# Value projection by seven half-size products in a fused hybrid-decoder step

## Chip, cores and metric

The kernel runs on one core of one Trainium2 chip (trn2). The metric is device time in microseconds of one execution, as the median of several runs.

## Reference

One decoder layer over 16 meta tokens and 512 prompt tokens plus 8 single-token decode rows. The part that matters here is the input projection and what becomes of its last column block, the attention values `dv`:

```python
h = rms_norm(x, g).astype(x.dtype)
p = h @ w_in                                   # (tokens, 1024) @ (1024, 3080), fp32
mq, mk, mv, mo, mi, mf, dq, dk, dv = jnp.split(p, split_points(), axis=-1)
...
v_rows = dv.reshape(B, T, H_DA, D_V_DA)        # output v_prompt / v_sample
...
a1 = softmax(q1 @ k1.T * scale), a2 = softmax(q2 @ k2.T * scale)   # causal
out = (a1 - lam * a2) @ v_rows
```

Behind it stand an mLSTM in chunked form, the output projection, a router and 32 SwiGLU experts, two per row.

## The kernel before, in words

All five engines run from one list, `ORDER`, that `schedule()` (L97) writes out by hand. Each engine goes through the list and issues its own part of every item, in that order, so an item that waits on an engine holds all later items on that engine. `fillings()` (L224) counts how often each PSUM bank is filled; `before`, `after` and `drained` (L593 to L604) turn these counts into waits: `before` waits until the bank's earlier content was read, `after` until the item has filled it, `drained` until the item's content was read.

The 536 rows are four tiles of 128 prompt rows and one tile of 24 (16 meta and 8 decode rows). For each tile an item `xt` brings normalised, transposed rows into `hT` (1024 features on 128 partitions times 8, by token): ScalarE squares the tile (L1180), GpSimd takes the root (`rsqrt`, L977 and L979), VectorE scales the rows (L1600), TensorE transposes them (L2148, banks `Sa` and `Sb` in turn) and VectorE multiplies by the gain while it copies them to `hT` (`transposed`, L1466). In item `xt` of tile 0 VectorE scales tiles 0 and 1; in item `xt` of tile j it first scales tile j + 1 and then writes tile j to `hT`:

```python
for i in ((0, 1) if j == 0 else (j + 1,) if j + 1 < NTILES else ()):
    dve.wait_ge(rsq, i + 1)
    v.tensor_scalar(hn[i % 2][0:n], X[0:n, i, :], rr[0:n, i:i + 1], ...)
...
transposed(item, tbanks(item), gmix, j)
```

SP's queue loads, in this order: row tiles 0 and 1, the value weights (2 MB), row tiles 2 and 3, the small tile, the query weights, small constants, the key weights. A block of weights has 512 columns and sits in one of three slots; a slot is loaded anew once the last item of its block is done (`block_end`, `load_block`, L674).

The projection goes block by block: `dv`, `dq`, `dk`, `mqk`, `mv`, `mo`. For `dv` the 512 prompt rows are done in four steps `acc` (L2220), one for each row tile: 8 passes over the features, 512 columns each, two records a pass (fp32). ScalarE copies each result to `DVt` (L1224). The other five blocks do the 512 prompt rows by seven products of halves (`prod`, L2235): rows, features and columns are each cut in two, and seven products of sums and differences of the 256-row and 256-column pieces take the place of eight plain ones (the scheme of Strassen and Winograd). `SEVEN` is their order, 1, 5, 2, 3, 6, 7, 4, in banks `a0` and `a1` in turn. Each is 2 x 4 passes of 256 columns. The four sums of the rows, `comb x 1` to `4`, are made once by VectorE (L1638), beside the fourth `acc` step; the four of a block's weights (`comb b 1` to `4`) are made in place in the block's slot, but for the first, which goes to `w_sum` at the head of `SC`. ScalarE copies products 1 and 5 out (L1234), VectorE adds products 2, 3, 6, 7 and 4 (L1580, L1581), the last three with a second addition behind 6 and 7. The 24-row tile of each block is an item `small` (L2252) in bank `t`, copied out by ScalarE. It needs the weights as they were loaded, so the weight sums 2, 3 and 4 come after it.

After `small dv` SP stores the values to the outputs (4 + 3 DMAs, L727 to L733), and after `small dq` it stores the decode rows' queries to `dec_q` (L715), waits for that store and broadcasts them back, 8 rows of which 6 at once (L718). VectorE multiplies cached key pages with them (`decscore`, L1704 and L1705), between the additions of the query and key blocks. Later stages are attention, the mLSTM, the output projection (`wa`, `wo`, L2444), the router and the experts in 17 turns (L2493, L2510), whose weights SP loads as buffers come free (L688).

`SC[:, 0:1024]` is also where ScalarE writes its throw-away squares of the row tiles at the start; `FT` holds the transposed features of `dq`, `dk` and `mqk`, the first of which is written by the first product of `dq`.

Of the kernel before, what the change touches and what calls it, by code (L numbers as in the profile page):

```python
# [77 lines left out]
BANK_OF = {n: "a%d" % (i % 2) for i, n in enumerate(SEVEN)}  # L78
# [18 lines left out]
def schedule():  # L97

    order = [("xt", 0), ("xt", 1)]
    for m in range(NT):  # L100
        order += [("acc", "dv", m)] + ([("xt", m + 2)] if m + 2 < NTILES else [])
        order += [("comb", "x", 1), ("comb", "x", 2), ("comb", "x", 3), ("comb", "x", 4)] if m == 2 else []
    order += [("small", "dv"), ("comb", "dq", 1)]
    score = lambda *rows: [("decscore", b) for b in rows]

    def parts(b, following):
        after = {1: [3], 5: [2], 2: [4]}
        items = {n: [("prod", b, n)] + [("comb", b, t) for t in after.get(n, ())] for n in SEVEN}
        if following:
            items[3] = items[3] + [("comb", following, 1)]  # L110
        return items

# [84 lines left out]
def banks_of(item):  # L197
# [6 lines left out]
    if kind == "prod":  # L204
        return (BANK_OF[item[2]],)
# [49 lines left out]
def build(nc, x_prompt, x_sample, cache_k, cache_v, state_C, state_n, state_m, page_table, meta_tokens,  # L255
# [7 lines left out]
    with ctx:  # L263
# [101 lines left out]

        def rows_half(i, j):

            return quarter(hT, j, i)
# [6 lines left out]
        def right_of(b, n):  # L375

            w = blkslot[BLOCKS.index(b) % 3]
            return {1: quarter(w, 0, 0), 2: quarter(w, 1, 0), 3: quarter(w, 1, 1), 4: quarter(w, 1, 0), 5: w_sum,
# [15 lines left out]
        def product_of(b, n):  # L394

            src = PS[BANK_OF[n]]
# [258 lines left out]
        def _(sp):  # L655
# [52 lines left out]
            for item in ORDER:  # L708
                kind = item[0]
                if kind in ("prod", "small") and item == block_end(item[1])[0] and PROJ.index(item[1]) + 3 < len(BLOCKS):  # L710
                    load_block(PROJ.index(item[1]) + 3)
                if kind == "small":
# [12 lines left out]
                    elif item[1] == "dv":  # L725
                        for i in range(NT):
                            sp.dma_start(v_prompt[0, 0, NMETA + 128 * i:NMETA + 128 * (i + 1)]  # L727
                                         .rearrange("t h d -> t (h d)"), DVt[:, i, :]).then_inc(v_out, 16)
                        sp.dma_start(v_prompt[0, 0, 0:NMETA].rearrange("t h d -> t (h d)"),
                                     DVt[0:NMETA, T4, :]).then_inc(v_out, 16)  # L730
                        sp.dma_start(v_sample[0, :, 0].rearrange("t h d -> t (h d)"),
                                     DVt[SX:NX, T4, :]).then_inc(v_out, 16)
                        sp.dma_start(DVt[S0:N4, T4, :], DVt[SX:NX, T4, :]).then_inc(v_out, 16)  # L733
# [430 lines left out]
        def _(act):  # L1164
# [27 lines left out]
            for item in ORDER:  # L1192
# [22 lines left out]
                elif kind == "acc":  # L1215
                    b, m = item[1:]
                    if (b, m) == ("dv", 3):
# [7 lines left out]
                elif kind == "prod":  # L1225
                    b, n = item[1:]
                    if n in (1, 5):
                        after(act, item, BANK_OF[n])
# [5 lines left out]
                        copy(result(b, 1, j), product_of(b, n), factor(b, j)).then_inc(freed[BANK_OF[n]], 1)  # L1234
# [206 lines left out]
        def _(dve):  # L1441
# [149 lines left out]
            for item in ORDER:  # L1591
# [23 lines left out]
                elif kind == "comb":  # L1615
                    b, n = item[1:]
                    if b == "x":
                        for j in range(NT):
                            drained(dve, ("xt", j), banks_of(("xt", j))[0])
                        dst, one, other = {1: (x_sum[1], rows_half(1, 0), rows_half(1, 1)), 2: (x_sum[2], x_sum[1], rows_half(0, 0)),  # L1620
                                           3: (x_sum[3], rows_half(0, 0), rows_half(1, 0)),
                                           4: (x_sum[4], rows_half(0, 1), x_sum[2])}[n]
                    else:
                        w = blkslot[BLOCKS.index(b) % 3]
                        if n == 1:
# [6 lines left out]
                        else:  # L1632
                            after(dve, ("prod", b, 1 if n == 2 else 2), "a0")
                        dst, one, other = {1: (w_sum, quarter(w, 0, 1), quarter(w, 0, 0)),
                                           3: (quarter(w, 0, 1), quarter(w, 1, 1), quarter(w, 0, 1)),
                                           2: (quarter(w, 0, 0), quarter(w, 1, 1), w_sum),
# [3 lines left out]
                elif kind == "prod" and item[2] in (2, 3, 6, 7, 4):  # L1640
                    b, n = item[1:]
                    r = BANK_OF[n]
                    after(dve, item, r)
                    part = product_of(b, n)
                    if n == 2:
                        drained(dve, ("prod", b, 1), BANK_OF[1])
                        add(result(b, 0, 0), part, factor(b, 0), result(b, 1, 0)).then_inc(freed[r], 1)
                    elif n == 3:
                        drained(dve, ("prod", b, 5), BANK_OF[5])
                        add(result(b, 0, 1), part, factor(b, 1), result(b, 1, 1)).then_inc(freed[r], 1)  # L1650
                    else:
                        if n == 6:
                            drained(dve, ("prod", b, 3), BANK_OF[3])
# [483 lines left out]
        def _(pe):  # L2137
# [54 lines left out]
            for item in ORDER:  # L2192
# [443 lines left out]
```

## Time and profile before

| | us |
|---|---|
| median of 3 runs | 635.32 (634.58 to 639.99) |
| the profiled execution, its own time | 636.5 |
| span of its profile | 634.7 |
| TensorE busy in the span | 577.9 (91%) |
| VectorE busy | 301.0 (47%) |
| ScalarE busy | 141.5 (22%) |
| GpSimd busy | 124.4 (20%) |

The span is what the trace covers; 1.8 us of the execution's own time lie around it. Matmuls are pipelined, so a busy TensorE isn't TensorE at its peak. The mean granted clock of TensorE is 0.965 of 2.4 GHz.

### The profile page before, as it was taken

The page shows a single profiled execution, that of the slowest core. Times are in us where ns is not written, and L with a number is a line of the kernel's source. Part 1 is how long each engine was busy: PE and PEld are TensorE (multiplying, and loading weights), DVE is VectorE, ACT ScalarE, POOL GpSimd, SP SyncE. Part 2 cuts the span into 40 slices and gives each one's busy share as a digit, 9 for nine tenths or more (in the row PEclk, how much of TensorE's full clock was granted, in tenths as well). Part 3 has the DMA queues.
Part 4 walks back from the last instruction along what each step waited for, and adds up shares of the span by engine and source line. Part 5 has one row for each costly group of instructions (what it writes and reads, how often), then busy time and mean ns, then how long its engine had stood idle before and what let it go on. Part 6 is the DMA issues. An engine that isn't in the chain of part 4 may idle for free.

```text
span 634.7 us, 9615 instructions
## 1 busy us (share of the span) xinstructions
PE 577.9 (91%) x3597; PEld 369.0 (58%) x3597; DVE 301.0 (47%) x662; ACT 141.5 (22%) x420; POOL 124.4 (20%) x205
## 2 busy tenths in 40 slices
PE   4999989889999899998999948999999996999795
PEld 2548768667657678664556635655555552555432
DVE  2352878745456545447767689132112311112056
ACT  3202051322335435332231111101101100101012
POOL 2443312203302001110222110111421120210023
PEclk9999999989899999999999967999999997999998
DMA  8647652713600301507499868999999999999994
GB/s 287 202 135 239 193 177 68 234 35 88 246 1 2 134 16 56 205 1 212 125 416 349 315 249 345 419 418 417 400 418 420 421 422 419 423 417 421 418 393 156
DMA packets 55114, 163.64 MB, mean 258 GB/s; under 512 B 15253, under 2 KB 23574, under 8 KB 42394
## 3 DMA queue, kind: packets, MB, share of 16 engines
q1 hardware_dynamic: 45290, 145.77, 59.6%
q0 software_dynamic: 7552, 17.19, 8.2%
q8 instruction: 30, 0.49, 0.3%
q10 hardware_dynamic: 2224, 0.04, 0.2%
q14 instruction: 18, 0.15, 0.1%
HBM read 148.71 MB, written 23.24 MB: 271 GB/s over the span
## 4 chain that ended last, share of the span: by engine, by line
PE 75%; DMA 12%; DVE 8%; ACT 3%; issue 2%; POOL 0%; SPq 0%; DVEq 0%; ACTq 0%; POOLq 0%
PE bank L2235 20%; PE scores L2510 8%; PE bank L2444 8%; PE bank_t L2493 7%; PE bank_p L2493 6%; DMA WS<-in_w_down_e 5%; DMA XHT<-in_w_down_e 5%; PE bank L2220 5%; PE scores L2329 2%; PE bank_p L2357 2%; DMA WS<-in_w_in 2%; PE bank L2483 2%; PE bank_t L2252 1%; PE bank_t L2391 1%; PE scores L2579 1%
## 5 line engine op out<-in xcount | busy, mean ns | idle before, releaser
L1089 POOL DMA_INDIRECT out_rows<-MVA,slot_ids x15 | 15.1, 1008 | 153.6 <-DVE MVA L2022 150.9
L2235 PE MATMUL bank<-more_places,WS 128*128 128x256 f32 x192 | 44.8, 391 | 0.0
L2493 PE MATMUL bank_p<-WS,XHT 128*64 128x256 f32 x256 | 43.3, 381 | 1.4 <-DMA XHT<-in_w_up_e 1.2
L2235 PEld LDWEIGHTS bank<-more_places,WS 128*128 128x128 f32 x192 | 37.1, 196 | 5.6 <-issue 0.3
L2493 PE MATMUL bank_t<-WS,XHT 128*64 128x256 f32 x224 | 39.4, 381 | 0.2 <-DVE XHT L2005 0.2
L977 POOL TENSOR_SCALAR rr<-ss 128x1 f32<-128x1 f32 (+3 forms) x25 | 7.2, 289 | 151.8 <-ACT XHT L1373 59.9
L2022 DVE COPY MVA<-scores 128x512 f32<-128x512 f32 x16 | 11.1, 691 | 50.5 <-PE scores L2510 50.5
L2493 PEld LDWEIGHTS bank_p<-WS,XHT 128*64 128x64 f32 x256 | 26.7, 137 | 13.7 <-DMA XHT<-in_w_up_e 1.7
L2235 PE MATMUL bank<-XHT,WS 128*128 128x256 f32 x144 | 34.2, 392 | 0.3 <-PE bank_t L2183 0.3
L2510 PE MATMUL scores<-WS,FT 128*64 128x512 f32 x72 | 28.2, 678 | 6.0 <-DMA WS<-in_w_down_e 6.0
L2100 DVE TENSOR_TENSOR MVA<-DVt,bank_p 128x256 f32<-128x256 f32 x9 | 3.8, 420 | 59.4 <-ACT DVt L1414 59.4
L2220 PE MATMUL bank<-WS,XHT 128*128 128x512 f32 x64 | 30.0, 623 | 1.9 <-DMA WS<-in_w_in 1.9
L2235 PEld LDWEIGHTS bank<-XHT,WS 128*128 128x128 f32 x144 | 28.0, 197 | 5.9 <-issue 2.0
L2493 PEld LDWEIGHTS bank_t<-WS,XHT 128*64 128x64 f32 x224 | 23.9, 137 | 11.2 <-issue 0.3
L2235 PE MATMUL bank<-WS,more_places 128*128 128x256 f32 x128 | 29.2, 381 | 0.4 <-PE bank_p L2183 0.4
L2444 PE MATMUL bank<-WS,FT 128*128 128x512 f32 x64 | 29.4, 602 | 0.2 <-DVE XHT L1824 0.2
L1182 ACT ACTIVATE MVA<-scores 128x512 f32<-128x512 f32 x18 | 10.6, 597 | 84.6 <-PE scores L2510 84.6
L2493 PE MATMUL bank_p<-XHT 128*64 128x256 f32 x160 | 28.7, 381 | 0.0
L2444 PE MATMUL bank<-WS,XHT 128*128 128x512 f32 x64 | 28.7, 594 | 0.0
L2493 PE MATMUL bank_t<-XHT 128*64 128x256 f32 x160 | 28.6, 381 | 0.0
L2100 DVE TENSOR_TENSOR MVA<-DVt,bank_t 128x256 f32<-128x256 f32 x8 | 3.4, 421 | 52.1 <-ACT DVt L1414 52.1
L1638 DVE TENSOR_TENSOR WS<-WS 128x1024 f32<-128x1024 f32 x20 | 24.4, 1221 | 6.4 <-PE bank_t L2252 3.8
(484 smaller groups left out, 1154.0 us busy)
## 6 DMA issues: line engine op xcount, KB each, us to landing
WS<-in_w_gate_e SPq DMA_DIRECT2D x16, 1024.0 KB, 20.9
WS<-in_w_up_e SPq DMA_DIRECT2D x14, 1024.0 KB, 19.8
WS<-in_w_down_e SPq DMA_DIRECT2D x14, 1024.0 KB, 28.1
WS<-in_w_in SPq DMA_DIRECT2D x6, 2048.0 KB, 11.9
XHT<-in_w_up_e SPq DMA_DIRECT2D x10, 1024.0 KB, 21.8
XHT<-in_w_down_e SPq DMA_DIRECT2D x9, 1024.0 KB, 27.3
XHT<-in_w_gate_e SPq DMA_DIRECT2D x8, 1024.0 KB, 29.1
FT<-in_w_up_e SPq DMA_DIRECT2D x6, 1024.0 KB, 19.2
```

Source lines behind the costliest of these rows:

```text
L1089: pool.indirect_dma_start(end_rows if i in ENDING else out_rows, bass.IndirectOffsetOnAxis(ap=slot_ids[:, c, 1:2].bitcast(u32), axis=0), Y ...
L1182: return act.activation(dst, src, ACT.Copy, scale=scale)
L1638: v.tensor_tensor(dst, one, other, ALU.add if (b, n) == ("x", 1) else ALU.subtract).then_inc(combined, 1)
L2022: v.tensor_copy(YO[s][:, 512:1024], Sps[:, 0, 512:1024]).then_inc(y1, 1)
L2220: mm = pe.matmul(PS[r][:, :], hT[:, k, 128 * m:128 * (m + 1)], blkslot[0][:, k, :], start=(k == 0), stop=(k == KC - 1))
L2235: mm = pe.matmul(PS[r][:, 256 * t:256 * t + 256], one, other, start=(k == 0), stop=(k == KC // 2 - 1))
L2329: mm = pe.matmul(Sps[0:n, m, a:last], dqT[r, h, c0:c0 + n], dkT[r, h, a:last], start=True, stop=True)
L2357: mm = pe.matmul(PS["p"][0:n, 0:DV], AT[:, i, 0:n], DVt[:, i, DV * h:DV * (h + 1)], start=False, stop=(i == j))
L2444: mm = pe.matmul(PS[b][0:n, :], rows[:, k, col(j):col(j) + n], blkslot[(6 + half) % 3][:, first + k, :], start=(k == 0), stop=(k == 3))
L2483: mm = pe.transpose(bank[k // 4][:, 128 * (k % 4):128 * (k % 4) + 128], src[:, k:D:KC], ident[:, :])
L2493: mm = pe.matmul(gu[64 * u:64 * u + 64, DE * g:DE * g + DE], rows[:, k, 64 * u:64 * u + 64], weights[kind, u][:, k, :], start=(k == 0), st ...
L2510: mm = pe.matmul(Sps[64 * u:64 * u + 64, 0, 512 * half:512 * half + 512], act_t[:, f, 64 * u:64 * u + 64], weights["down", u][:, f, 512 * ...
```

## The change

The four `acc` steps are replaced by seven products. The items of the value block are written into the order by hand: products 1 and 2 between the turns of the row tiles, then the 24-row product, then products 5, 3, 6, 7, 4, with the sums of rows and weights between them. The value block has a bank order of its own (`FIRST_SEVEN`, `bank_of`). Its first weight sum goes to `FT`. Products that read row sums now wait for the sums' own counts. The seven value stores move on SP from behind `small dv` to the block's last item, ahead of the next weight load. The diff, without lines that only exchange `BANK_OF[n]` for `bank_of(b, n)`:

```diff
+FIRST_SEVEN = (1, 2, 5, 3, 6, 7, 4)
+def bank_of(b, n):
+    return "a%d" % ((FIRST_SEVEN if b == "dv" else SEVEN).index(n) % 2)
...
 def schedule():
-    order = [("xt", 0), ("xt", 1)]
-    for m in range(NT):
-        order += [("acc", "dv", m)] + ([("xt", m + 2)] if m + 2 < NTILES else [])
-        order += [("comb", "x", 1), ("comb", "x", 2), ("comb", "x", 3), ("comb", "x", 4)] if m == 2 else []
-    order += [("small", "dv"), ("comb", "dq", 1)]
...
     def parts(b, following):
         after = {1: [3], 5: [2], 2: [4]}
...
+    d = parts("dv", "dq")
+    order = [("xt", 0), ("xt", 1), ("comb", "dv", 1), d[1][0], ("xt", 2), d[2][0], ("xt", 3), ("xt", 4)]
+    order += [("comb", "x", 1), ("small", "dv"), ("comb", "dv", 3), ("comb", "x", 2)] + d[5] + d[2][1:]
+    order += [("comb", "x", 4)] + d[3][:1] + [("comb", "x", 3)] + d[6] + d[7] + d[4] + d[3][1:]
...
+        first_w_sum = FT[:, 0:1024].rearrange("p (k n) -> p k n", n=256)
...
+            if b == "dv":
+                return DVt[:, 2 * i:2 * i + 2, 256 * j:256 * j + 256]
...
@@ sync: the value stores, and then the next weight load @@
+                if item == block_end("dv")[0]:
+                    drained(sp, *block_end("dv"))
+                    drained(sp, ("small", "dv"), "t")
+                    for i in range(NT):
+                        sp.dma_start(v_prompt[0, 0, NMETA + 128 * i:NMETA + 128 * (i + 1)]
+                                     .rearrange("t h d -> t (h d)"), DVt[:, i, :]).then_inc(v_out, 16)
...
                 if kind in ("prod", "small") and item == block_end(item[1])[0] and PROJ.index(item[1]) + 3 < len(BLOCKS):
                     load_block(PROJ.index(item[1]) + 3)
...
-                    elif item[1] == "dv":
-                        for i in range(NT):
-                            sp.dma_start(v_prompt[0, 0, NMETA + 128 * i:NMETA + 128 * (i + 1)]
-                                         .rearrange("t h d -> t (h d)"), DVt[:, i, :]).then_inc(v_out, 16)
...
@@ scalar @@
-                elif kind == "acc":
-                    b, m = item[1:]
-                    if (b, m) == ("dv", 3):
+                elif kind == "prod":
+                    b, n = item[1:]
+                    if (b, n) == ("dv", 3):
                         g = w_in[0].rearrange("(p k) n -> p k n", k=KC)[:, :, W_COLS["gates"]:W_COLS["gates"] + 8]
...
-                    after(act, item, "a%d" % (m % 2))
-                    src = PS["a%d" % (m % 2)]
-                    copy(DVt[:, m, :], src[:, :]).then_inc(freed["a%d" % (m % 2)], 1)
...
@@ vector @@
+                        if n == 2:
+                            dve.wait_ge(combined, COMBINED["comb", "x", 1])
...
+                        w_one = first_w_sum if b == "dv" else w_sum
...
@@ vector, item decsel @@
+                    drained(dve, *block_end("dv"))
...
@@ tensor @@
-                elif kind == "acc":
-                    b, m = item[1:]
-                    r = "a%d" % (m % 2)
-                    if m == 0:
-                        pe.wait_ge(block_in[0], 16)
-                    before(pe, item, r)
-                    drained(pe, ("xt", m), banks_of(("xt", m))[0])
-                    for k in range(KC):
-                        mm = pe.matmul(PS[r][:, :], hT[:, k, 128 * m:128 * (m + 1)], blkslot[0][:, k, :],
-                                       start=(k == 0), stop=(k == KC - 1))
-                    mm.then_inc(filled[r], 1)
                 elif kind == "prod":
...
-                        pe.wait_ge(combined, COMBINED[{5: ("comb", b, 1), 3: ("comb", "x", 4), 6: ("comb", b, 2),
-                                                       7: ("comb", b, 3), 4: ("comb", b, 4)}[n]])
+                        needs = {5: (b, 1), 3: ("x", 4), 6: (b, 2), 7: (b, 3), 4: (b, 4)}[n]
+                        pe.wait_ge(combined, max(COMBINED[("comb",) + needs], COMBINED["comb", "x", {5: 1, 6: 2, 7: 3}.get(n, 1)]))
                     before(pe, item, r)
+                    if b == "dv":
+                        for j in (0, 1) if n in (1, 2) else range(NT):
+                            drained(pe, ("xt", j), banks_of(("xt", j))[0])
+                        if n == 1:
+                            pe.wait_ge(block_in[0], 16)
...
@@ tensor, item pv @@
-                        drained(pe, ("acc", "dv", 3), "a1")
+                        drained(pe, *block_end("dv"))
```

## Rows read from the trace of the kernel before

**Rows 1.** The page's chain that ended last, shares of the span by engine
```profile
PE 75%; DMA 12%; DVE 8%; ACT 3%; issue 2%; POOL 0%; SPq 0%; DVEq 0%; ACTq 0%; POOLq 0%
```

**Rows 2.** The same chain in order of time: start us, us, what
```profile
13.10 8.77 PE bank L2220 x16
...
22.75 6.87 PE bank L2220 x16
29.62 0.88 PE scores L2148 x8
...
38.35 7.06 PE bank L2220 x16
45.42 1.92 PE bank_t L2252 x64
48.62 1.95 PE bank_t L2252 x64
...
54.57 20.92 PE bank L2235 x96
```

**Rows 3.** Timeline, 14 to 19 us: start, us, engine, line, what [idle before <-releaser]
```profile
14.34 1.06 ACT L1180 ACTIVATE WS<-XHT 128x1024 f32<-128x1024 f32 x1 [7.52 <-DMA XHT<-in_x_prompt]
...
16.50 0.75 DVE L1600 TENSOR_SCALAR XHT<-XHT,rr 128x1024 f32<-128x1024 f32 x1 [5.61 <-POOL rr L979]
...
17.17 1.28 DVE L1466 TENSOR_TENSOR XHT<-scores,gmix 128x512 f32<-128x512 f32 x2
```

**Rows 4.** Timeline of VectorE, 23 to 46 us
```profile
23.99 0.73 DVE L1600 TENSOR_SCALAR XHT<-XHT,rr 24x1024 f32<-24x1024 f32 x1
...
38.39 0.42 DVE L1466 TENSOR_TENSOR XHT<-scores,gmix 128x96 f32<-128x96 f32 x2 [6.57 <-PE scores L2148]
...
40.58 1.23 DVE L1638 TENSOR_TENSOR more_places<-XHT 128x1024 f32<-128x1024 f32 x1
...
44.35 1.23 DVE L1638 TENSOR_TENSOR more_places<-XHT,more_places 128x1024 f32<-128x1024 f32 x1
```

**Rows 5.** TensorE's waits (total, times, longest); chain pieces; a window (clock third from the end)
```profile
PE bank L2235 <- ACT MO L1182: 2.6, 1, 2.6
PE bank_p L2276 <- ACT XHT L1319: 2.0, 2, 1.8
...
126.70 4.70 PE bank L2235 x16
...
136.24 5.19 PE bank L2235 x16
...
221.89 3.72 PE bank L2235 x16
...
126.50:127.00 0.50, 0.50 (x3) 0.41 (x3) 0.00 (x0) 0.50 (x5) 0.00 (x0) 0.50 0.00 0
```

**Rows 6.** Timeline of SP's queue and VectorE, 47 to 70 us; the page's row of a DMA issue
```profile
47.36 0.55 SPq L681 DMA_DIRECT2D WS<-in_w_in  x1
...
48.50 2.27 SPq L727 DMA_DIRECT2D out<-DVt  x4
...
52.66 0.50 SPq L715 DMA_DIRECT2D dec_q<-XHT  x1
...
60.20 1.76 SPq L718 DMA_DIRECT2D MVA<-dec_q  x4
...
67.08 0.69 DVE L1704 TENSOR_TENSOR MO<-MO,MVA 128x512 f32<-128x512 f32 x1
...
69.72 0.68 DVE L1581 SCALAR_TENSOR_TENSOR FT<-bank,FT 128x512 f32<-128x512 f32 x1
...
MVA<-dec_q SPq DMA_DIRECT2D x7, 256.0 KB, 4.0
```

**Rows 7.** Waits of TensorE and of SP's queue, 310 us to the end
```profile
PE scores L2510 <- DMA WS<-in_w_down_e: 6.4, 2, 6.0
...
SPq L688 <- PE bank L2444: 6.4, 1, 6.4
```

More of the change, by code:

```diff
@@ L77 @@
 SEVEN = (1, 5, 2, 3, 6, 7, 4)
-BANK_OF = {n: "a%d" % (i % 2) for i, n in enumerate(SEVEN)}
+FIRST_SEVEN = (1, 2, 5, 3, 6, 7, 4)
+def bank_of(b, n):
+    return "a%d" % ((FIRST_SEVEN if b == "dv" else SEVEN).index(n) % 2)
 UNITS = [(j, h) for j in (4, 0, 1, 2, 3) for h in range(H)]
@@ L97, in schedule @@
 def schedule():
-    order = [("xt", 0), ("xt", 1)]
-    for m in range(NT):
-        order += [("acc", "dv", m)] + ([("xt", m + 2)] if m + 2 < NTILES else [])
-        order += [("comb", "x", 1), ("comb", "x", 2), ("comb", "x", 3), ("comb", "x", 4)] if m == 2 else []
-    order += [("small", "dv"), ("comb", "dq", 1)]
-    score = lambda *rows: [("decscore", b) for b in rows]
     def parts(b, following):
@@ L111, in parts @@
         return items
+    d = parts("dv", "dq")
+    order = [("xt", 0), ("xt", 1), ("comb", "dv", 1), d[1][0], ("xt", 2), d[2][0], ("xt", 3), ("xt", 4)]
+    order += [("comb", "x", 1), ("small", "dv"), ("comb", "dv", 3), ("comb", "x", 2)] + d[5] + d[2][1:]
+    order += [("comb", "x", 4)] + d[3][:1] + [("comb", "x", 3)] + d[6] + d[7] + d[4] + d[3][1:]
+    score = lambda *rows: [("decscore", b) for b in rows]
     q, k = parts("dq", "dk"), parts("dk", "mqk")
@@ L204, in banks_of @@
     if kind == "prod":
-        return (BANK_OF[item[2]],)
+        return (bank_of(*item[1:]),)
     if kind in ("wo", "wa"):
@@ L377, in right_of @@
             w = blkslot[BLOCKS.index(b) % 3]
-            return {1: quarter(w, 0, 0), 2: quarter(w, 1, 0), 3: quarter(w, 1, 1), 4: quarter(w, 1, 0), 5: w_sum,
+            return {1: quarter(w, 0, 0), 2: quarter(w, 1, 0), 3: quarter(w, 1, 1), 4: quarter(w, 1, 0), 5: first_w_sum if b == "dv" else w_sum,
                     6: quarter(w, 0, 0), 7: quarter(w, 0, 1)}[n]
@@ L394, in product_of @@
         def product_of(b, n):
-            src = PS[BANK_OF[n]]
+            src = PS[bank_of(b, n)]
             if b == "mv":
@@ L709, in _ @@
                 kind = item[0]
+                if item == block_end("dv")[0]:
[4 more added lines that the diff above has]
+                                     .rearrange("t h d -> t (h d)"), DVt[:, i, :]).then_inc(v_out, 16)
+                    sp.dma_start(v_prompt[0, 0, 0:NMETA].rearrange("t h d -> t (h d)"),
+                                 DVt[0:NMETA, T4, :]).then_inc(v_out, 16)
+                    sp.dma_start(v_sample[0, :, 0].rearrange("t h d -> t (h d)"),
+                                 DVt[SX:NX, T4, :]).then_inc(v_out, 16)
+                    sp.dma_start(DVt[S0:N4, T4, :], DVt[SX:NX, T4, :]).then_inc(v_out, 16)
                 if kind in ("prod", "small") and item == block_end(item[1])[0] and PROJ.index(item[1]) + 3 < len(BLOCKS):
@@ L1221, in _ @@
                         act.dma_start(wg[:, :, 32:32 + H], g[:, :, H:2 * H]).then_inc(wg_in, 16)
-                    after(act, item, "a%d" % (m % 2))
-                    src = PS["a%d" % (m % 2)]
-                    copy(DVt[:, m, :], src[:, :]).then_inc(freed["a%d" % (m % 2)], 1)
-                elif kind == "prod":
-                    b, n = item[1:]
                     if n in (1, 5):
-                        after(act, item, BANK_OF[n])
+                        after(act, item, bank_of(b, n))
                         if (b, n) == ("mv", 1):
@@ L1632, in _ @@
                         else:
-                            after(dve, ("prod", b, 1 if n == 2 else 2), "a0")
-                        dst, one, other = {1: (w_sum, quarter(w, 0, 1), quarter(w, 0, 0)),
+                            after(dve, ("prod", b, 1 if n == 2 else 2), bank_of(b, 1 if n == 2 else 2))
+                        dst, one, other = {1: (w_one, quarter(w, 0, 1), quarter(w, 0, 0)),
                                            3: (quarter(w, 0, 1), quarter(w, 1, 1), quarter(w, 0, 1)),
-                                           2: (quarter(w, 0, 0), quarter(w, 1, 1), w_sum),
+                                           2: (quarter(w, 0, 0), quarter(w, 1, 1), w_one),
                                            4: (quarter(w, 1, 0), quarter(w, 1, 0), quarter(w, 0, 0))}[n]
@@ L1641, in _ @@
                     b, n = item[1:]
-                    r = BANK_OF[n]
+                    r = bank_of(b, n)
                     after(dve, item, r)
@@ L1652, in _ @@
                         if n == 6:
-                            drained(dve, ("prod", b, 3), BANK_OF[3])
+                            drained(dve, ("prod", b, 3), bank_of(b, 3))
                         kept = result(b, 1, 0)
```

13 lines of the change are left out of this document (4 added, 9 removed).

## Prediction

> **What bounds the kernel now.** I read the chain that ended last first. TensorE holds 75% of it and DMA 12% [rows 1], so what moves a TensorE step in time moves the end, unless a later stage waits for something that doesn't move with it. Next I read the pieces of that chain in order of time between 13 and 51 us, where the value projection stands [rows 2]. The reader is to see four pieces of 16 matmul records (8.77, twice 6.87, 7.06 us; the third, at 30.50, is like the second and not shown), a turn of a row tile between each two, the 24-row product of the value block at 45.42, and the query block's 24-row product at 48.62. That last start is my mark: from there on the program is the same, so what the change does to the time is how far the mark moves, plus what it does to the queues behind. Between 13.10 and the mark TensorE waits only 1.28 us (45.42 + 1.92 to 48.62). Then I read the timeline of the other engines in the same stretch, for what a product needs that a 128-row step did not need [rows 3, 4].
>
> **The change part by part.** All is worked out in the profiled execution (span 634.7, its time 636.5; 1.8 us lie outside the span, and it lies 1.2 over the median of 635.32). Differences are carried to the median as they are. A measurement of this kernel tells about 1%, 6.4 us, from no change. Hand-overs between engines of about a tenth are left out on both sides.
>
> *Removed:* 4 steps of 8 passes of 512 columns, 8.77 + 2 x 6.87 + 7.06 = 29.57 us [rows 2]. *Added:* 7 products of 16 records of 256 columns. The query block's six in one piece take 20.92, so 3.49 each [rows 2]; 7 make 24.4. On matmul work alone this is a gain of 5.1, before the clock is counted. It isn't the answer, as the products don't need the same things.
>
> *The start.* The first 128-row step needs row tile 0 and the weights; it waits for the weights and starts at 13.10 [rows 2]. Product 1 needs tiles 0 and 1. VectorE turns tile 1 into the transposed rows only at 17.17, until 18.45, though TensorE had transposed it long before, because its queue first scales tile 2, which waits 5.61 us for the root of that tile, and tile 2 lands only at 14.34, behind the 2 MB of value weights on the same DMA queue [rows 3]. The change leaves this order alone. So TensorE starts at 18.45 instead of 13.10: 5.35 us lost at once. The sums of the weights (one VectorE subtraction at 18.45) are needed only for product 5 and cost nothing here.
>
> *Product 1's clock.* TensorE has idled before it, as it had before the 8.77 step, which is 1.9 longer than its like [rows 2]. The trace doesn't show a product at this place. From below it is 3.49 (full clock), from above 6.98 (all at half). Products that began just when the granted clock had fallen to 0.50, the 1.2 GHz level, took 4.70 and 5.19 [rows 5]; I take 5.2, as the one at 136.24 began at the fall, and this one begins before any rise.
>
> *The walk from there.* Product 1 ends at 18.45 + 5.2 = 23.65. The turn of tile 2 takes 0.88 [rows 2]: 24.53. Product 2 needs nothing new: 28.02. Now VectorE's order counts. It must add product 2 (0.68, as the sum at 69.72 [rows 6]): 28.70; scale tile 4 (0.73): 29.43; turn tile 3 (1.28, as tile 1 [rows 3]): 30.71; then it comes to tile 4, and from there to its first sum of the rows took 40.58 - 38.39 = 2.19 before [rows 4]: 32.90. In this stretch TensorE transposes tiles 3 and 4 and runs the 24-row product, with short pauses, and is done by about 33.1. The first row sum ends at 32.90 + 1.23 = 34.13 [rows 4], and product 5 runs to 37.62. Product 3 needs the fourth row combination, and VectorE does it sixth: first row sum, a weight difference, the second row sum, two weight differences, then it. Its steps follow each other at (44.35 - 40.58)/3 = 1.26 [rows 4], so it ends at 32.90 + 5 x 1.26 + 1.23 = 40.41. TensorE stands from 37.62 to 40.41: 2.8 us. Before, all these row combinations lay beside the fourth 128-row step and cost nothing; that cover is what the change takes away. Product 3 ends at 43.90. The third row combination waits behind product 3's sum on VectorE (43.90 + 0.68 + 1.23 = 45.81), but product 7 needs it only at 47.39, so that wait is hidden. Products 6, 7 and 4 add 10.47: 54.37. The query block's 24-row product follows at once, since its bank has long been free, so the old wait of 1.28 is gone.
>
> The mark moves from 48.62 to 54.37: **+5.75 us**. By parts: start +5.35, products 5.2 + 6 x 3.49 - 29.57 = -3.43, waits the rest.
>
> *The pause ahead of product 3.* Does the clock hold over 2.8 us? The rows say both. A pause of 1.8 in a stretch with little work ahead of it (the wait of L2276 [rows 5]) was followed by 0.50 and a product of 4.70; a pause of 2.6 (the wait on MO [rows 5]) by one of 3.72 at 221.89, so at full clock. Here three shorter pauses stand within the 10 us before, as in the first case. I take the fall as the likelier, at 4.70 - 3.49 = 1.2 to 5.19 - 3.49 = 1.7, so +1.5. The Trainium skill (TensorE: Matmul & The Clock Gate, "A second HAM failure mode: psum-queue depth-cycling") has it that TensorE that idles briefly between groups of matmuls which take turns on banks swings between its two clock levels; the piece at 126.70 agrees with it, the one at 221.89 doesn't. By that rule the sum is 7.2, without it 5.75.
>
> *The stores.* Seven value stores and the next weight load change places on SP's queue and move from the 24-row product to the end of product 4; SP's query store stands behind both. Before: load issued at 47.36, stores from 48.50, query store at 52.66, its receipt at 60.20, and only then the broadcasts [rows 6]. Their first use on VectorE, at 67.08, comes 18.46 after the mark and was not waiting for them. After, with T for the new mark: product 4 summed at T + 0.7, seven stores (52.66 - 48.50 = 4.16) to T + 4.9, load 0.55, query store at T + 5.4. The receipt comes 7.5 after the query store (T + 12.9) if the distance to it counts, or 12.8 after the load (T + 17.7) if the load does; the broadcast lands 4.0 later [rows 6]: T + 16.9 to T + 21.7, against a need at T + 18.46. So it is between 1.5 early and 3.2 late. VectorE then holds the sum of the query block's product 6 (69.72 to 70.40), for whose bank its seventh product waits, which starts at 54.57 + 5 x 3.49 = 72.0: 1.6 us of cover [rows 2, 6]. The price is thus 0 to 1.6 us; I take 0, since most of the span between the ends is covered.
>
> *At nothing:* the copies of products 1 and 5 on ScalarE (idle here), the sums on VectorE after product 6 (the next need is far), the first weight sum's place in the feature tile (free until the query block writes), the changed wait at the decode selection (over 100 us later).
>
> *Later stages.* Expert weights are the next bound: TensorE waits 6.4 us for them in one group, but SP issues the first of them on waits for TensorE's own steps (6.4 us on the output projection's bank) [rows 7]. They move with the mark, so I expect nothing given back.
>
> Sum: 5.75 + 1.5 = 7.2. Span 634.7 + 7.2 = 641.9, and for the median 635.3 + 7.2 = **642.5 us**.
>
> **Rivals.**
> 1. *The clock holds through the pause.* All else as above: 635.3 + 5.75 = 641.1. For it: the product at 221.89 after 2.6; against it: the thin stretch before.
> 2. *The broadcasts come late.* For it: the query store's receipt took 7.5 us before, with the load five microseconds ahead of it; now the load is directly ahead. Against it: the stores are mostly done when the load starts. Price 1.6: 642.5 + 1.6 = 644.1. The Trainium skill (DMA: Bandwidth & Descriptors, "Queues, rings and completion order") says that a ring's descriptors are taken in order and that a completion is signalled only after all earlier writes of that engine have landed; the receipt at 60.20 agrees, and by that rule this rival is the outcome.
> 3. *VectorE keeps ahead (faster).* One mechanism: if tile 1 were turned before the weights land and the row combinations stood ready, TensorE would never wait on VectorE: 13.10 as start, products 26.14 for 29.57, and the 1.28 wait gone: -4.7, so 630.6. It decides where tile 1 is turned: below 13.10 it wins, at 18.45 it loses. Against it stand [rows 3], since nothing there is touched.
> 4. *The delay is hidden.* If expert loads did start by other things than TensorE, its 6.4 us wait for them would swallow most of the delay: about 637. Against it stand [rows 7].
>
> **How the numbers follow.** Forecast 45%, rival 1 27%, rival 2 13%, rival 4 10%, rival 3 5%. Product 1's bounds move each of them by -1.7 to +1.8. Slower by over 1% means above 641.7: most of the forecast (38), a third of rival 1 (10), rival 2 (13): 61%. Faster: rival 3, less a little: 4%. The rest, 35%, within 1%. The range goes down past rival 1 with a fast product 1 (639.4) into rival 4's side, to 638.5, and up to rival 2 with a slow product 1: 645.5.
>
> **What would show it.** Right: TensorE's first product near 18.5, after VectorE's turn of tile 1; product 1 near 5 us; a pause of about 2.8 ahead of product 3, ended by VectorE; the query block's 24-row product near 54 to 56 without a wait before it. Wrong: a start near 13; no pause; VectorE waiting on DMA ahead of its first cache score; or a mark that moved while the span did not, with less waiting for expert weights.

## The result, and the profile after

| | before | after |
|---|---|---|
| median, us | 634.99 (634.58 to 639.99, 4 runs) | 644.85 (642.62 to 647.07, 4 runs) |
| the profiled execution, its own time | 636.5 | 642.62 |
| span of its profile | 634.7 | 640.9 |

The ratio, which is one of means, is 1.0137 (95% interval 1.0075 to 1.0199): the change makes the kernel slower, by 4.8 to 12.6 us. The median of after lies inside the range of the prediction, 2.35 us above the predicted 642.5. The two traces are 6.2 apart in span, less than the medians (9.9): the profiled execution of after is the lowest of its four runs, and that of before lies 1.5 above its median. The three other runs of after have no trace.

The page's chain that ended last, shares by engine, of after:

```profile
PE 72%; DMA 11%; DVE 10%; ACT 3%; issue 2%; POOL 0%; SPq 0%; DVEq 0%; ACTq 0%; POOLq 0%
```

Beside [rows 1], TensorE lost three points of the chain and VectorE won two. Where, the pieces of that chain in order of time say (start us, us, what):

```profile
16.24 0.75 DVE XHT L1607
17.00 1.21 DVE XHT L1473 x2
...
18.30 5.70 PE bank L2240 x16
...
33.06 1.24 DVE more_places L1648
...
39.35 1.24 DVE more_places L1648
...
40.63 14.08 PE bank L2240 x64
54.72 1.88 PE bank_t L2257 x64
```

In [rows 2] TensorE's pieces followed one another from 13.10 on. Now VectorE stands in the chain twice: up to 18.30, where it scales tile 2 and then turns tile 1, and from 28.37 to 40.59, where it ends with six steps at L1648, of which the first and the last are shown. The last line is the mark, the query block's 24-row product: 54.72 for 48.62, so +6.10. (In TensorE's timeline, where neighbouring records overlap a little, it starts at 54.65; the marks of the runs below are read there, and their gains are against 54.65.) The span moved by 6.2, so nearly all of the loss in this execution lies ahead of the mark.

TensorE's own timeline in the stretch (in brackets the idle time before, and who ended it):

```profile
18.30 5.70 PE L2240 MATMUL bank<-WS,XHT 128*128 128x256 f32 x16 [6.86 <-DVE XHT L1473]
...
31.43 2.56 PE L2257 MATMUL bank_t<-WS,XHT 128*24 128x128 f32 x64 [0.61 <-DVE XHT L1473]
34.34 4.54 PE L2240 MATMUL bank<-FT,more_places 128*128 128x256 f32 x16 [0.34 <-DVE more_places L1648]
40.63 10.63 PE L2240 MATMUL bank<-WS,more_places 128*128 128x256 f32 x48 [1.76 <-DVE more_places L1648]
```

The pause ahead of product 3 (the first of the three in the last line) is there and VectorE ends it. But it is 1.76 long, not 2.8, because product 5 before it is long, 4.54 for 3.49. The 24-row product is long too (2.56; it takes 1.95 elsewhere), but product 5 waited for VectorE's row sum anyway. The windows of a microsecond show the clock (granted clock third from the end):

```profile
32.00:33.00 1.00, 1.00 (x40) 1.00 (x34) 0.90 (x4) 0.00 (x0) 1.00 (x1) 0.81 1.05 410
...
35.00:36.00 1.00, 1.00 (x4) 0.82 (x3) 0.97 (x2) 0.15 (x1) 0.70 (x2) 0.50 0.31 53
36.00:37.00 1.00, 1.00 (x6) 0.87 (x6) 0.96 (x2) 0.00 (x0) 0.69 (x2) 0.99 0.67 229
...
41.00:42.00 1.00, 1.00 (x6) 0.90 (x5) 0.00 (x0) 0.00 (x0) 0.55 (x4) 1.00 0.55 16
```

The clock fell to 0.50 (1.2 GHz) between 32 and 33, in the 24-row product, behind two short pauses (0.55 ahead of tile 4's turn and 0.61 behind it), and was back at 36; product 3 ran at 2.4 GHz. So it fell earlier than I forecast.

The value stores, now ahead of the weight load on SP's queue, and what the decode scores wait for, on SP and then on VectorE:

```profile
59.21 0.57 SPq L691 DMA_DIRECT2D WS<-in_w_in  x1
59.83 0.55 SPq L736 DMA_DIRECT2D dec_q<-XHT  x1
68.12 2.44 SPq L739 DMA_DIRECT2D MVA<-dec_q  x5
```

```profile
71.86 1.21 DVE L1648 TENSOR_TENSOR WS<-WS 128x1024 f32<-128x1024 f32 x1
73.10 0.69 DVE L1714 TENSOR_TENSOR MO<-MO,MVA 128x512 f32<-128x512 f32 x1
```

The query store's receipt lets the broadcasts go at 68.12, 8.3 us behind the store (7.5 in [rows 6]). The first cache score starts at 73.10, right behind VectorE's weight sum and not behind a DMA: 18.45 after the mark in the timeline, 18.46 in before. At the far end TensorE's wait for expert weights is as long as it was (6.4 in [rows 7]):

```profile
PE scores L2515 <- DMA WS<-in_w_down_e: 6.1, 2, 5.7
```

### The profile page after: what moved, and what is told of

It reads as the page before. It is cut to its first block, busy times and chain, and to the rows that moved or that the text cites. A ratio compares the mean times of both kernels' runs of the same rounds, so it can differ in the third digit from the quotient of the medians.

```text
span 640.9 us, 9746 instructions
## 1 busy us (share of the span) xinstructions
PE 576.8 (90%) x3645; PEld 380.0 (59%) x3645; DVE 310.7 (48%) x673; ACT 140.4 (22%) x418; POOL 125.7 (20%) x205
## 4 chain that ended last, share of the span: by engine, by line
PE 72%; DMA 11%; DVE 10%; ACT 3%; issue 2%; POOL 0%; SPq 0%; DVEq 0%; ACTq 0%; POOLq 0%
PE bank L2240 24%; PE scores L2515 8%; PE bank L2449 8%; PE bank_t L2498 7%; PE bank_p L2498 6%; DMA WS<-in_w_down_e 5%; DMA XHT<-in_w_down_e 5%; PE scores L2334 2%; DMA XHT<-in_x_prompt 2%; PE bank_p L2362 2%; PE bank L2488 2%; PE bank_t L2257 1%; PE bank_t L2396 1%; PE bank_p L2359 1%; PE scores L2584 1%
## 5 line engine op out<-in xcount | busy, mean ns | idle before, releaser
L2240 PE MATMUL bank<-WS,XHT 128*128 128x256 f32 x144 | 36.6, 412 | 9.4 <-DVE XHT L1473 6.9
L2498 PE MATMUL bank_p<-WS,XHT 128*64 128x256 f32 x256 | 43.3, 381 | 1.5 <-DMA XHT<-in_w_up_e 1.2
L2240 PE MATMUL bank<-WS,more_places 128*128 128x256 f32 x176 | 39.9, 381 | 2.2 <-DVE more_places L1648 1.8
L2240 PEld LDWEIGHTS bank<-WS,XHT 128*128 128x128 f32 x144 | 29.3, 208 | 15.2 <-issue 8.0
L2240 PEld LDWEIGHTS bank<-WS,more_places 128*128 128x128 f32 x176 | 32.7, 190 | 7.6 <-DVE more_places L1648 2.2
L2449 PE MATMUL bank<-WS,XHT 128*128 128x512 f32 x64 | 28.7, 594 | 0.0
```

Source lines behind the costliest of these rows:

```text
L2240: mm = pe.matmul(PS[r][:, 256 * t:256 * t + 256], one, other, start=(k == 0), stop=(k == KC // 2 - 1))
L2449: mm = pe.matmul(PS[b][0:n, :], rows[:, k, col(j):col(j) + n], blkslot[(6 + half) % 3][:, first + k, :], start=(k == 0), stop=(k == 3))
L2498: mm = pe.matmul(gu[64 * u:64 * u + 64, DE * g:DE * g + DE], rows[:, k, 64 * u:64 * u + 64], weights[kind, u][:, k, :], start=(k == 0), st ...
```

## The experiments

Ratios are of means, to runs of the kernel before on the same chip. Nothing of the computation is left out in any of them; the unit-matrix products in some are extra work on TensorE whose result a later product or step overwrites. Each run has one trace, so what is read from a single timeline holds for one execution. My theory: the start (VectorE's order of scaling and turning) and the place of the row sums in VectorE's list cost the 6 us, and the clock adds to it. The rivals: the stores, the clock alone, or the seven products themselves.

**e1: tile 1 is turned before tile 2 is scaled** (VectorE, item `xt`, on the kernel after).

```diff
+                    if j == 1:
+                        transposed(item, tbanks(item), gmix, j)
                     for i in ((0, 1) if j == 0 else (j + 1,) if j + 1 < NTILES else ()):
...
-                    transposed(item, tbanks(item), gmix, j)
+                    if j != 1:
+                        transposed(item, tbanks(item), gmix, j)
```

> Undoes one wait of the changed kernel: VectorE writes tile 1 to the transposed rows before it scales tile 2, so product 1 no longer stands behind tile 2's load and root. If VectorE's queue sets the start: product 1 starts at the landing of the value weights, about 13.1 us instead of 18.3, all later steps of the block come 5.2 earlier, the query block's 24-row product starts near 49.5 instead of 54.7, and the time falls by about 5 us, to nearly that of the kernel before. If the cost lies in the products or in the stores instead, product 1 starts earlier and the time falls by under 2 us.

Measured: 638.58 us, ratio 1.0031 (1.0000 to 1.0061). TensorE's timeline of e1:

```profile
12.96 3.69 PE L2243 MATMUL bank<-WS,XHT 128*128 128x256 f32 x16 [1.51 <-DMA WS<-in_w_in]
...
24.82 2.95 PE L2260 MATMUL bank_t<-WS,XHT 128*24 128x128 f32 x64 [0.61 <-DVE XHT L1473]
29.28 5.26 PE L2243 MATMUL bank<-FT,more_places 128*128 128x256 f32 x16 [1.51 <-DVE more_places L1651]
35.58 10.63 PE L2243 MATMUL bank<-WS,more_places 128*128 128x256 f32 x48 [1.04 <-DVE more_places L1651]
...
49.59 1.95 PE L2260 MATMUL bank_t<-WS,XHT 128*24 128x128 f32 x64
```

Product 1 now waits for the weights, as the first 128-row step did, and the mark comes at 49.59 for 54.65: 5.1 of the 6.0 us are VectorE's order of two steps at the start. The time fell too: the intervals of e1 and after do not overlap. Product 1 took 3.69 there for 5.70. With its start 5.34 earlier, it ends 7.35 earlier, but the first row sum comes only 5.1 earlier. VectorE's timeline of e1 has the wait that surfaces:

```profile
26.35 0.15 DVE L1618 CAST pfl<-pidx 128x1 f32<-128x1 int32 x1 [1.68 <-POOLq L1025]
```

In the item of tile 4 VectorE also works out page numbers, from constants that GpSimd makes behind the roots of the row tiles. In before and after VectorE came there later and did not wait. The clock's fall at the 24-row product and the pause ahead of product 3 stayed.

**e2: the row sums 1, 2 and 4 stand ahead of the weight sums** in the written order (kernel after otherwise).

```diff
-    order += [("comb", "x", 1), ("small", "dv"), ("comb", "dv", 3), ("comb", "x", 2)] + d[5] + d[2][1:]
-    order += [("comb", "x", 4)] + d[3][:1] + [("comb", "x", 3)] + d[6] + d[7] + d[4] + d[3][1:]
+    order += [("comb", "x", 1), ("small", "dv"), ("comb", "x", 2)] + d[5][:1] + [("comb", "x", 4), ("comb", "dv", 3), ("comb", "dv", 2)]
+    order += d[3][:1] + [("comb", "x", 3)] + d[2][1:] + d[6] + d[7] + d[4] + d[3][1:]
```

> Changes only the order of sums on VectorE: the row sums 1, 2 and 4 first, then the weight sums. If the pause of 1.8 us ahead of product 3 is VectorE's order, it goes, and the query block's 24-row product starts 1.8 us earlier, near 52.9, with the time 1 to 2 us lower; the fall of the clock at the 24-row product stays. If the pause is only where another wait surfaces (weights, banks), product 6 or 7 waits instead and the mark stays at 54.7.

Measured: 643.34 us, ratio 1.0113 (1.0065 to 1.0161). TensorE's timeline of e2:

```profile
34.02 4.27 PE L2240 MATMUL bank<-FT,more_places 128*128 128x256 f32 x16
38.13 10.52 PE L2240 MATMUL bank<-WS,more_places 128*128 128x256 f32 x48
...
52.03 1.95 PE L2257 MATMUL bank_t<-WS,XHT 128*24 128x128 f32 x64
```

Product 3 starts at 38.13 without a pause, and the mark is 2.6 earlier than in after. So the pause is the row sum's place in VectorE's list. It was 1.76 of the 2.6; the rest is shorter waits and products ahead of it, product 1 (5.24 for 5.70) among them. In the time 2.6 us can't be told from nothing here: the interval holds the ratio of after.

**e3: SP loads the next weights ahead of the value stores**, as the kernel before did. The two lines that call `load_block` stand before the stores:

```diff
+                if kind in ("prod", "small") and item == block_end(item[1])[0] and PROJ.index(item[1]) + 3 < len(BLOCKS):
+                    load_block(PROJ.index(item[1]) + 3)
                 if item == block_end("dv")[0]:
                     drained(sp, *block_end("dv"))
...
-                if kind in ("prod", "small") and item == block_end(item[1])[0] and PROJ.index(item[1]) + 3 < len(BLOCKS):
-                    load_block(PROJ.index(item[1]) + 3)
```

> Exchanges two things on SP's queue alone: the next weight load is issued ahead of the seven value stores. If the stores cost nothing (the forecast's view), the time stays within 1 us and VectorE's first cache score stays at 73.1. If the late broadcasts of the queries cost time, the receipt of the query store comes 3 us or more earlier than 68.1 and the score, and with it the later products, come earlier too.

Measured: 643.11 us, ratio 1.0097 (1.0065 to 1.0129). SP's queue of e3:

```profile
56.83 0.55 SPq L691 DMA_DIRECT2D WS<-in_w_in  x1
...
61.77 0.46 SPq L736 DMA_DIRECT2D dec_q<-XHT  x1
68.93 2.24 SPq L739 DMA_DIRECT2D MVA<-dec_q  x5
```

The receipt takes 7.2 us from the store here and 8.3 in after, so standing directly behind the load costs the store about 1 us. VectorE's first cache score comes at 75.13, 18.46 behind this kernel's mark of 56.67, so that microsecond reaches nobody: the stores cost nothing in either order. What this trace shows besides is the clock's fall where I had forecast it. TensorE's timeline of e3, then its windows:

```profile
34.92 3.72 PE L2240 MATMUL bank<-FT,more_places 128*128 128x256 f32 x16 [0.96 <-DVE more_places L1648]
41.22 12.07 PE L2240 MATMUL bank<-WS,more_places 128*128 128x256 f32 x48 [2.58 <-DVE more_places L1648]
...
56.67 1.95 PE L2257 MATMUL bank_t<-WS,XHT 128*24 128x128 f32 x64
```

```profile
38.00:40.00 2.00, 0.64 (x3) 0.21 (x2) 1.93 (x3) 0.60 (x1) 1.66 (x4) 1.00 0.62 195
...
42.00:44.00 2.00, 2.00 (x7) 1.55 (x6) 0.00 (x0) 0.00 (x0) 1.12 (x7) 0.50 0.00 0
```

The 24-row product and product 5 ran at full clock (3.72), the pause was 2.58, and product 3 began at 0.50: three products take 12.07 for 10.63, so +1.44.

**e4 and e8: unit-matrix products ahead of product 1**, 20 of them in e4 and 29 in e8 (kernel after otherwise), so that TensorE doesn't idle before it.

```diff
                     before(pe, item, r)
+                    if (b, n) == ("dv", 1):
+                        for _ in range(20):
+                            pe.matmul(PS[r][:, 0:128], ident[:, :], ident[:, :], start=True, stop=True)
```

> Adds 20 products of the unit matrix with itself on TensorE ahead of product 1, into the bank that product 1 then overwrites; nothing else. If product 1's 5.7 us is the clock alone, the granted clock is at 1.00 when product 1 starts, product 1 takes about 3.6 us, and everything after comes 2.1 us earlier, time down by about 2 us. If its length comes from somewhere else (operands, the bank), it stays at 5 us or more.

> As the run with 20 unit products, which ended 2.2 us before product 1 and left it at 5.4 us; now 29, to end just ahead of it. If product 1's length is the clock alone, the granted clock is 1.00 through product 1, it takes 3.5 to 3.7 us, and the mark comes 1.5 to 2 us earlier than 54.7. If not, it stays above 5.

Measured: e4 642.59 us, ratio 1.0074 (1.0039 to 1.0109); e8 643.05 us, ratio 1.0105 (1.0075 to 1.0135). In e4 they ended at 16.1, TensorE idled 2.17 us, the granted clock fell to 0.50 as product 1 began, and product 1 still took 5.38, so e4 did not decide it. In e8 they reach up to product 1. TensorE's timeline of e8:

```profile
18.78 3.62 PE L2243 MATMUL bank<-WS,XHT 128*128 128x256 f32 x16
...
39.30 12.31 PE L2243 MATMUL bank<-WS,more_places 128*128 128x256 f32 x48 [2.25 <-DVE more_places L1648]
...
55.00 1.95 PE L2260 MATMUL bank_t<-WS,XHT 128*24 128x128 f32 x64
```

With no idle ahead of it, half a microsecond later, product 1 takes 3.62: its 5.70 was the clock (granted 0.50 from its start to 22 in after, 1.00 in e8). But the mark gained nothing, though product 3 started 1.3 earlier. In this execution the clock fell at the 24-row product (3.04) and again at product 3 (12.31 for three products).

**e7: eight unit-matrix products in the small gaps** around tile 4's turn, the 24-row product and product 5 (3, 3 and 2; kernel after otherwise), so that the clock doesn't fall there.

```diff
+                    if j == T4:
+                        before(pe, ("prod", "dv", 5), "a0")
+                        for _ in range(3):
+                            pe.matmul(PS["a0"][:, 0:128], ident[:, :], ident[:, :], start=True, stop=True)
                     pe.wait_ge(hn_ready, j + 1)
                     transpose_rows(hn[j % 2], item, j)
...
```

> Adds to the changed kernel 3 products of the unit matrix ahead of tile 4's turn, 3 ahead of the 24-row product and 2 ahead of product 5, into a bank that product 5 overwrites; nothing else. If the fall of the clock between 31 and 37 us is due to TensorE's short pauses there, it goes: the 24-row product takes 1.95 instead of 2.56, product 5 3.5 instead of 4.5, and the mark comes up to 1 us earlier (the pause ahead of product 3, set by VectorE, takes back what product 5 gains). If the fall has another cause, both stay long.

Measured: 644.61 us, ratio 1.0131 (1.0093 to 1.0169). TensorE's timeline of e7:

```profile
33.80 3.72 PE L2247 MATMUL bank<-FT,more_places 128*128 128x256 f32 x16
40.10 10.63 PE L2247 MATMUL bank<-WS,more_places 128*128 128x256 f32 x48 [2.58 <-DVE more_places L1648]
...
54.11 1.95 PE L2266 MATMUL bank_t<-WS,XHT 128*24 128x128 f32 x64
```

Product 5 is 0.8 shorter, the pause behind it 0.8 longer, and product 3 starts when VectorE's row sum ends. So the fall at the 24-row product, which the trace of after shows, costs next to nothing. That the filling prevented the fall isn't shown: e3 had none there either, without it. The same 2.58 us of pause as in e3 was followed here by full clock.

**e5: both orders mended.** e1's edit, and row tiles, row sums and weight sums in another order (VectorE also waits for the 24-row product ahead of the weight sums that overwrite its operands):

```diff
-    order = [("xt", 0), ("xt", 1), ("comb", "dv", 1), d[1][0], ("xt", 2), d[2][0], ("xt", 3), ("xt", 4)]
-    order += [("comb", "x", 1), ("small", "dv"), ("comb", "dv", 3), ("comb", "x", 2)] + d[5] + d[2][1:]
-    order += [("comb", "x", 4)] + d[3][:1] + [("comb", "x", 3)] + d[6] + d[7] + d[4] + d[3][1:]
+    order = [("xt", 0), ("xt", 1), ("comb", "dv", 1), d[1][0], ("xt", 2), ("xt", 3), ("comb", "x", 1), d[2][0], ("xt", 4)]
+    order += [("comb", "x", 2)] + d[5][:1] + [("small", "dv"), ("comb", "x", 4), ("comb", "dv", 2)] + d[3][:1]
+    order += [("comb", "x", 3), ("comb", "dv", 3)] + d[6] + d[2][1:] + d[7] + d[4] + d[3][1:]
```

> VectorE turns tile 1 first, and the block's items are put in another order: tile 3 is turned and row sum 1 made before product 2 is added, product 5 stands ahead of the 24-row product, row sum 4 and weight sum 2 ahead of product 3's addition. If VectorE's queue is the whole cost of the change, TensorE never waits for it: start at 13.0, five or six products at 3.5 and one between 3.5 and 5.2, turns 2.9, the 24-row product 2.0, so the query block's 24-row product starts between 42.5 and 44.5 and the time is 4 to 6 us below the kernel before. If the products of halves cost something else (banks, operands), the mark stays above 47 and the time within 1 us of the kernel before.

Measured: 635.36 us, ratio 0.9992 (0.9963 to 1.0022), span of its profile 631.5. The slowdown is gone, and no gain over the kernel before can be told: the 4 to 6 us that I expected did not come. The mark is at 45.3, 0.8 later than the latest I had expected.

**e6: e1's edit in the kernel before**, as a control.

> The same exchange on VectorE (tile 1 turned before tile 2 is scaled) in the kernel before. If the exchange helps only because product 1 needs tile 1, it does nothing here, where the first step needs tile 0 alone: mark at 48.6, time within 1 us. If it helps by itself (an earlier VectorE), the time falls here too, by 3 us or more.

Measured: 637.12 us, ratio 1.0010 (0.9975 to 1.0044). TensorE's timeline of e6:

```profile
46.59 1.95 PE L2255 MATMUL bank_t<-WS,XHT 128*24 128x128 f32 x64 [1.32 <-ACT DVt L1182]
```

In the time, turning tile 1 first is worth nothing where a step needs one tile. The mark missed: 46.59 for an expected 48.6, because the first step starts 0.4 earlier and takes 7.13 for 8.77. That step needs tile 0 alone, so I can't lay its length to the exchange; it may be that the trace of before caught a slow one.

**e9: e5 with unit-matrix products** ahead of tile 0's turn (12) and ahead of product 1 (6); **e10: the same products in e6.**

> The order of items of e5 (tile 1 turned first, row sums 1, 2 and 4 early) with 12 unit-matrix products ahead of tile 0's transposes and 6 between tile 1's transposes and product 1, so that TensorE has no idle stretch over half a microsecond from about 4 us to product 1. My theory: what kept the mark of e5 at 45.3 instead of 43.4 is that product 1 came at about half the rate of records, as in the kernel before's first step (8.77 against 6.87), because TensorE had hardly worked before it; then product 1 takes 3.6 here, the mark is at 43.3 to 43.8, and the time lies 1.5 to 2 us below e5's, so 633 to 634 beside 635.4, a ratio to the kernel before of 0.995 to 0.998. Rival: product 1's length is a matter of chance from run to run (e1 had 3.69 at the same place with nothing ahead of it): then the median gains half of that or less. Second rival: the later low-clock stretches move and take it back, as in e8: mark earlier, median as in e5.

> The kernel before with tile 1 turned first (e6) and the same unit products: 12 ahead of tile 0's transposes and 6 ahead of the first 128-row step. My theory: the first step takes 6.9 to 7.0 in place of 8.77, the mark comes at 46.6 to 46.8 (48.62 in the profile of before), the time is 1 to 2 us below the kernel before: ratio 0.997 to 0.999. Against e9 the seven products are then worth 3 to 3.4 us at best, not the 5.1 of the matmul work alone. Rival (the later low-clock stretches take it back): a ratio of 1.000 to 1.002, as e6 had.

Measured: e9 635.62 us, ratio 0.9994 (0.9966 to 1.0022); e10 636.36 us, ratio 1.0011 (0.9990 to 1.0032). TensorE's timeline of e5, of e9 and of e10:

```profile
12.88 5.46 PE L2245 MATMUL bank<-WS,XHT 128*128 128x256 f32 x16 [1.46 <-DVE XHT L1473]
...
20.67 3.62 PE L2245 MATMUL bank<-WS,XHT 128*128 128x256 f32 x16
```

```profile
12.91 3.69 PE L2252 MATMUL bank<-WS,XHT 128*128 128x256 f32 x16 [0.81 <-DMA WS<-in_w_in]
17.06 1.16 PE L2164 MATMUL scores<-ident,XHT 128*128 128x128 f32 x8 [0.45 <-DVE XHT L1609]
19.72 1.16 PE L2164 MATMUL scores<-ident,XHT 128*128 128x128 f32 x8 [1.50 <-DVE XHT L1609]
20.71 3.62 PE L2252 MATMUL bank<-WS,XHT 128*128 128x256 f32 x16
...
45.35 1.95 PE L2269 MATMUL bank_t<-WS,XHT 128*24 128x128 f32 x64
```

```profile
12.78 7.13 PE L2229 MATMUL bank<-WS,XHT 128*128 128x512 f32 x16 [1.12 <-DMA WS<-in_w_in]
...
46.67 1.95 PE L2261 MATMUL bank_t<-WS,XHT 128*24 128x128 f32 x64 [1.32 <-ACT DVt L1182]
```

My theory for e9 fell. Product 1 was fast, 3.69 for 5.46 (in e1 it was 3.69 with nothing ahead of it, so the added products aren't shown to be the cause), but product 2 starts at 20.71 as it did in e5 (20.67), and the mark stays at 45.35 for an expected 43.3 to 43.8. What holds product 2 is tile 3's turn, which waits for scaled rows. VectorE's timeline of e9 has the reason, and a second wait:

```profile
18.91 0.75 DVE L1609 TENSOR_SCALAR XHT<-XHT,rr 128x1024 f32<-128x1024 f32 x1 [0.78 <-POOL rr L991]
...
27.10 0.15 DVE L1618 CAST pfl<-pidx 128x1 f32<-128x1 int32 x1 [1.32 <-POOLq L1025]
```

VectorE waits for the root of tile 3, and that tile is loaded behind the value weights. Then it waits for GpSimd's constants, as in e1; row sums 2 and 4 come behind that, and product 3, ahead of which TensorE waits 0.45 us for row sum 4. So product 1's clock is beside the path there; by this trace the late load and GpSimd's work behind it are on it, which no run tests. In e10 the control came out as expected in its mark (46.67) and not in its time. The added products aren't shown to do anything there: e6, without them, has the same first step of 7.13 and a mark of 46.59.

Between e9 and e10 the mark differs by 1.3 us (also between e5 and e6): in these traces that is what seven products are worth in place of four steps with both orders mended. In the time it can't be told from nothing. At equal clock the matmul work is 4 x 6.87 - 7 x 3.49 = 3.05 us less (the 5.1 of the prediction held the slow first step). VectorE's waits take 2.40 of it in e9 (0.45 and 1.50 above, 0.45 more ahead of product 3), and e10's old wait of 1.32 gives that back: 1.97. Of the 0.65 left, 0.13 is the later start; the rest I did not separate.

## Why the prediction was right, step by step, and where it missed

*The start* held: 18.30 for 18.45, ended by VectorE's turn of tile 1 behind the scaling of tile 2. e1 shows it as the cause, and that it is worth 5.1 us of the mark together with product 1's clock, up to the wait for GpSimd's constants.

*Product 1's clock* held as a mechanism (e8: 3.62 without idle time ahead) and was sized low: 5.70 for 5.2. Its length lies 5.09 to 6.43 in the profiles of after, e2, e3, e4 and e7, inside the bounds of 3.49 and 6.98.

*The walk* held: first row sum at 33.06 for 32.90, row sum 4 ready and product 3 started at 40.63 for 40.41. e2 shows that the pause is VectorE's order. At 1.76 for 2.8 it was shorter, as product 5 ran at the low clock; where product 5 ran at full clock, in e3 and e7, it was 2.58. The mark without the clock's fall was forecast at +5.75 and came at +6.10: 0.5 more for product 1, less 0.15 for the start.

*The clock at the pause ahead of product 3* is the step that failed in the trace of after. I put +1.5 there; the fall came earlier, at the 24-row product, and that one lies beside VectorE's work and costs next to nothing (e7). By the traced execution alone, rival 1 (the clock holds) has the outcome: +5.75 for a measured +6.10. The size was right where the fall did come: +1.44 in e3 and 1.68 in e8. So in these traces of nearly the same kernel the fall belongs there in some executions and not in others. The Trainium skill (TensorE: Matmul & The Clock Gate, "A second HAM failure mode: psum-queue depth-cycling") tells of a kernel in which TensorE, idling briefly between groups of matmuls, swings between its two clock levels. These traces agree in kind: in after the fall follows pauses of 0.55 and 0.61; but e3 and e7 show the same pause of 2.58 with and without a fall.

*The stores* were priced at nothing and cost nothing: e3. Rival 2 is out, though its receipt did come later, 8.3 us behind the store for 7.2 with the load farther ahead. In after the load lands 9.1 us after its issue, at 68.3, and the receipt is there at 68.12, within 0.2 of it. The Trainium skill (DMA: Bandwidth & Descriptors, "Queues, rings and completion order") says that a completion is signalled only after all earlier writes of that engine have landed, and this agrees. What rival 2 had wrong was the size: the 12.8 from load to receipt in before held the seven stores between the two, where the load itself landed after 10.1. So its 3.2 us of lateness did not follow from the rule.

*Later stages* held: 6.1 us of wait for expert weights where 6.4 stood; rival 4 is out.

*Rival 3* was no outcome of this change, but e5 comes near to what it described, and shows its price was too high: a mark of 45.3 where 48.62 - 4.7 = 43.9 was forecast, and no gain in the median.

What stays open is the median. It moved by 9.9 us (8.7 by the means, interval 4.8 to 12.6) for a forecast 7.2, the traced execution by 6.1; that it lies in the range can't be credited to the clock term, which the one trace did not show. e3, the same work with two steps of SP exchanged, has a ratio of 1.0097, about 6.2 us, and 72 later runs of the kernel before, on three chips, have medians of 636.1 to 636.8 for the 635.0 here, so I take the 9.9 to be partly the luck of four runs. Another part may lie in the trace that I started from: with the first step of e6 and e10 (7.13) for its 8.77, the sum would have been 1.6 us larger, an estimate. That the three untraced runs had the clock's fall at product 3 as well is possible, and not shown; the slowest of them (647.07) has a mean granted clock of 0.958 where the traced one has 0.957, so in that mean it doesn't show.

## What to carry to other kernels

A scheme that saves matmul work by combining pieces makes the first product wait for the last of its pieces. Before the saved work is counted, walk through the list of the engine that prepares them: here two steps in VectorE's order cost 5.1 us, and a row sum in sixth place a pause of 1.8 to 2.6, against 3.05 saved. Expect the next wait to surface once one is mended, as GpSimd's constants did in e1. Where a low clock stands beside another engine's work, repairing it gives nothing (e7), and a fast product ahead of a late load gives nothing either (e9).

## What the runs showed of the hardware that I had not expected

The place of the clock's falls changes between executions of nearly the same program: at the 24-row product in after, at product 3 in e3, at both in e8. A fall at product 3 cost 1.4 and 1.7 us there, and the profiles don't tell ahead which pause it will be. It may add to the scatter of the runs (634 to 644 us for the kernel before), and I have no experiment that shows it to be the cause.

The granted clock isn't the whole of TensorE's rate at the start of the program. Product 1 took 3.69 in e1 and 5.46 in e5, from nearly the same start (12.96 and 12.88), with nothing added ahead of it, and with a granted clock of 1.00 all through in both. TensorE's windows of e1, then of e5:

```profile
14.00:15.00 1.00, 1.00 (x7) 1.00 1.03 338
```

```profile
14.00:15.00 1.00, 1.00 (x4) 1.00 1.08 330
```

The same microsecond holds 7 records in e1 and 4 in e5. The kernel before's first step took 8.77 at a granted clock of 1.00, and the same step 7.13 in e6 and e10. What sets the rate there stays open.
